# An attention stage with weight loads, output-weight splits, q/k turns and the value products of two tile pairs moved in the schedule

## The chip, the cores and the metric

The kernel runs on one core of one Trainium2 chip. The metric is the device time of one execution in microseconds (us); lower is better. TensorE (PE) multiplies, VectorE (DVE), ScalarE (ACT) and GpSimd (POOL) work on tiles, and SyncE (SP) issues DMAs, as ScalarE's queue also does.

## The reference, cut to what matters

Two layers on a sequence of 1024 tokens of width 1024, float32. The first is stick-breaking attention with 8 heads of 128, the second an HGRN2 recurrence. The change touches the first alone:

```python
def stick_breaking_layer(h, norm_gain, w_in, q_gain, k_gain, w_out):
    u = rms_norm(h, norm_gain)
    q, k, v, gate = jnp.split(u @ w_in, 4, axis=-1)
    q = rms_norm(split_heads(q, SB_HEADS), q_gain)
    k = rms_norm(split_heads(k, SB_HEADS), k_gain)
    o = merge_heads(stick_breaking_attention(q, k, split_heads(v, SB_HEADS)))
    return (o * jax.nn.silu(gate)) @ w_out
```

In the attention, the weight of key s for query t is beta(t,s) times the product of 1 - beta(t,j) over the keys j between s and t, where beta is a sigmoid of the scaled score.

## The kernel before, in words

**Exact products.** Every float32 operand of a matmul is split into an upper part (a copy that ScalarE makes) and a lower part (a subtraction, on VectorE). One product is three matmuls (`matmul_exact`, lines 25 to 30).

**Heads and steps.** While head h is attended to, head h+1 is projected. A head is one call of `step`, in each engine's program, with USES = 10 steps i: in steps 0 to 7 a projection of 128 tokens to q, k and v (128x384, 8 row blocks kt of three matmuls each), in steps 8 and 9 the two halves of the gate (128x512, again 8 row blocks). Heads 0 to 5 follow the plan `PLAIN` (line 348), a table of what an engine does "before", in "mid" and "after" the projection of step i. Heads 1 to 4 are two passes of a hardware loop over two heads each; heads 6 and 7 have plans of their own (`SQUEEZED`, `LAST`).

**What a plain head does.** Its eight query tiles are taken in the order 4, 5, 6, 7, 2, 3, 0, 1; k counts them, and k = 2m and 2m + 1 make pair m.

- "scores" (before step k): PE multiplies q by k (`scores`, line 1188), ScalarE makes two sigmoids of each piece (lines 740 and 742), VectorE runs the scan over them (line 923), multiplies (line 927) and turns the result within 32x32 blocks (`flip`, line 934).
- SyncE stores the flipped weights to DRAM and reads two quarters back (`carry`, line 593); ScalarE's queue issues the other two quarters ("read", in mid of step k + 1, line 757).
- "settle" (before step k + 2): ScalarE copies the upper part of the weights that came back (line 771), VectorE subtracts the lower part (line 973). The two halves of `wt_hi` and `wt_lo` hold one pair, so a settle of the next pair waits until PE has finished the value products of the pair before (line 770).
- "outputs" (after steps 3, 5, 7 and 9): PE multiplies pair 0, 1, 2 and 3 by the values (`outputs`, line 1239, which waits for the lower parts), and VectorE multiplies them by the gate (line 990).

**The projection's own chain.** ScalarE copies the projected tile (line 832), VectorE sums its squares (line 1049), GpSimd makes the inverse norm and scales the key (lines 1123 to 1135), and PE turns q and k of two tiles in steps 3, 5, 7 and 9, ahead of row block kt = 2 (`turn_qk`, line 1177; the place is in line 1316). ScalarE and VectorE split what was turned (lines 820 to 822 and 1029 to 1031). After the gate's halves ScalarE makes a sigmoid (line 796) and VectorE multiplies (line 998).

**Loads and splits on the side.** At the end of step 9, behind the second gate sigmoid, ScalarE's queue issues three loads of weights of 512 KB for head h + 3 (line 858). In heads 1 to 4 two rows of the output weights are split in four halves: SyncE loads a half (line 265), ScalarE copies its upper part (line 274), VectorE subtracts the lower part at the end of steps 0, 1, 5 and 6 (lines 282 and 1067), and SyncE stores both (line 290), in between its carries (`SPLITS_AFTER`, line 382). SyncE also stores the gated outputs of the head before, behind the first carry (line 613). Each engine and each queue goes through its program in order.

Of the kernel before, what the change touches and what calls it, by code (L numbers as in the profile page):

```python
# [259 lines left out]
def flat(t):  # L260

    return t[:, :, :].rearrange("p a b -> p (a b)")
# [16 lines left out]
                   ACT.Copy).then_inc(link["w_hi_made"], 1)  # L279


def split_half_lo(dve, m_in, link, group, j):

    _, cols = split_rows(j)
    dve.wait_ge(link["w_hi_made"], group * 4 + j + 1)
    dve.tensor_tensor(flat(m_in[0])[:, cols].bitcast(F32R), flat(m_in[0])[:, cols], flat(m_in[1])[:, cols],
                      ALU.subtract).then_inc(link["w_lo_made"], 1)


# [35 lines left out]
def build_attention(nc, c, small_inputs, x, gain, stage, m_in, link, w_in, w_out, ut_hi, ut_lo,  # L325
# [13 lines left out]
    def unit_blocks(i, u):  # L339

        if i == 4:
# [3 lines left out]
    PAIRS = TILES // 2  # L345

    FIRST = {"before": {}, "mid": {}, "after": {}}
    PLAIN = {"before": {k: ([("settle", 0, k - 2)] if k >= 2 else []) +
                        ([("scores", 0, k)] if k < TILES else []) for k in range(USES)},
             "mid": {k: [("read", 0, k - 1)] for k in range(1, TILES + 1)},  # L350
             "after": {k: [("outputs", 0, (k - 3) // 2)] for k in range(3, USES, 2)}}
    SQUEEZED = {"before": {0: [("scores", 0, 0), ("scores", 0, 1)],
                           1: [("turn", 0, 0), ("turn", 0, 1), ("scores", 0, 2), ("scores", 0, 3)],
                           2: [("turn", 0, 2), ("turn", 0, 3), ("scores", 0, 4)],
# [25 lines left out]
    GATE_EARLY = IN_ORDER[:6] + [("gate", 0), ("qkv", 6), ("qkv", 7), ("gate", 1)]  # L380
    SPLIT_AT = [0, 1, 5, 6]
    SPLITS_AFTER = {0: ("store", 0), 1: ("store", 1), 3: ("load", 2), 4: ("load", 3), 5: ("store", 2), 6: ("store", 3)}
    QUARTER = P // 4
    CARRIED = HEADS - 2

    with ExitStack() as ctx:
# [192 lines left out]
        def _(sp):  # L579
# [10 lines left out]
                    sp.wait_ge(w_ready[p], h)  # L590
                load_columns(sp, stage, w_in, h, p).then_inc(w_loaded[p], 16)

            def carry(h, k, group):

                sp.wait_ge(flipped, TILES * h + k + 1)
                width = (tile_of(h, k) + 1) * P
                sp.dma_start(flips[k, :, 0:width], skip[k % 2][:, 0:width]).then_inc(flip_stored[k % 2], 16)
                sp.wait_ge(flip_stored[k % 2], 16 * (PAIRS * h + k // 2 + 1))
                for c in range(2):
                    if c == 1 and group is not None:  # L600
                        for i in range(2):
                            sp.wait_ge(link["w_parts_stored"][i], group * 64 + 64)
                    read_flipped(sp, h, k, c)

            def carry_all(h, b, group, previous=None):

                if group is not None:
                    for i in range(2):
                        load_raw_half(sp, m_in, w_out, link, group, i)
                for j in range(TILES):  # L610
                    carry(h, j, group if j == TILES - 1 else None)
                    if j == 0 and previous is not None:
                        store(previous, 1 - b)
                    if group is not None and j in SPLITS_AFTER:
                        what, part = SPLITS_AFTER[j]
                        if what == "load":
                            load_raw_half(sp, m_in, w_out, link, group, part)
                        else:
                            store_half(sp, m_in, w_out, link, group, part)

            def store(h, b):
                sp.wait_ge(o_gated, PAIRS * h + PAIRS)
# [29 lines left out]
            for layer in range(2):  # L652
                sp.dma_start(c["logits"][:, layer, :],
                             small_inputs["logits"][layer].rearrange("(h d) -> d h", d=P),
                             allow_slow_non_contiguous=True).then_inc(small_loaded, 16)
            carry_all(0, 0, None)
            with sp.Fori(0, 2) as pair:
                for b in (1, 0):
                    carry_all(pair * 2 + 2 - b, b, pair * 2 + 1 - b, pair * 2 + 1 - b)
            carry_all(HEADS - 3, 1, None, HEADS - 4)  # L660
            store(HEADS - 3, 1)
            for k in range(2):
                load_mixed_early(sp, m_in, mixed, link, k)
# [11 lines left out]
        def _(act):  # L675
# [8 lines left out]
            def load(h, p):  # L684

                act.wait_ge(w_ready[p], h)
                load_columns(act, stage, w_in, h, p).then_inc(w_loaded[p], 16)
# [111 lines left out]
            def step(h, b, plan, projects):  # L799
                n, nb = h + 1, 1 - b  # L800
                for i in range(USES):
# [38 lines left out]
                    if plan is FIRST and i == USES - 1:  # L840
                        for p in range(3):
                            load(2, p)
                    if plan is SQUEEZED and i == USES - 1:
                        gate_sigmoids(n, nb, i, t)
                    attend(h, b, plan, "after", i)
# [7 lines left out]
                        gate_sigmoids(n, nb, i, t)  # L853
                    if plan is PLAIN and i == 7:
                        load(h + 2, 3)
                    if plan is PLAIN and i == USES - 1 and not (isinstance(h, int) and h == HEADS - 3):
                        for p in range(3):
                            load(h + 3, p)
                    if splits_rows(h) and i in SPLIT_AT:
                        split_half_hi(act, m_in, link, h - 1, SPLIT_AT.index(i))  # L860

# [12 lines left out]
        def _(dve):  # L874
# [126 lines left out]
            def step(h, b, plan, projects):  # L1001
                n, nb = h + 1, 1 - b
                for i in range(USES):
# [59 lines left out]
                    attend(h, b, plan, "after", i)  # L1063
                    if projects and kind == "gate" and not (plan is SQUEEZED and i == USES - 1):
                        finish_gate(n, nb, i, t)
                    if splits_rows(h) and i in SPLIT_AT:
                        split_half_lo(dve, m_in, link, h - 1, SPLIT_AT.index(i))

            norm_x(0)
            split_lo_half(0, 0)  # L1070
# [10 lines left out]
        def _(pool):  # L1081
# [26 lines left out]
            def step(h, b, plan, projects):  # L1108
# [3 lines left out]
                for i in range(NAT):  # L1112
# [20 lines left out]
                    if i >= 4 or not known_first(n):  # L1133
                        pool.wait_ge(qk_turned, PAIRS * n + (i - 4) // 2 + 1)
                    pool.tensor_tensor(raw[i % 4][:, 1, :], raw[i % 4][:, 1, :], rms[:, 1:2].to_broadcast([P, P]),
                                       ALU.mult).then_inc(k_ready, 1)

            heads(pool, step)

        @block.tensor  # L1140
        def _(pe):
# [144 lines left out]
            def step(h, b, plan, projects):  # L1286
                n, nb = h + 1, 1 - b
                for i in range(USES):
# [4 lines left out]
                    if projects:  # L1293
# [19 lines left out]
                        for kt in range(KT):  # L1313
                            if known_first(n) and i < TILES and kt == KT // 2:
                                pe.wait_ge(ut_ready, 2 * i + 2)
                            if i >= 3 and i % 2 == 1 and kt == (KT - 2 if plan is SQUEEZED and i == 9 else 2):
                                turn_qk(h, (i - 3) // 2, plan)
                            if known_first(n) and i + 1 < TILES and kt == KT // 2:
                                turn_x(i + 1)
                            if kind == "qkv":  # L1320
                                rows = slice(t * P, (t + 1) * P)
                                last = matmul_exact(pe, p_proj[i % 2][:, 0:3, :].rearrange("p a b -> p (a b)"),
                                                    ut_hi[:, kt, rows], ut_lo[:, kt, rows],
                                                    w_qkv_hi[:, kt, :, :].rearrange("p a b -> p (a b)"),
                                                    w_qkv_lo[:, kt, :, :].rearrange("p a b -> p (a b)"),
                                                    kt == 0, kt == KT - 1)
                            else:
                                cols = slice(t * HALF, (t + 1) * HALF)
                                last = matmul_exact(pe, p_wide[i % 2], w_gate_hi[:, kt, :],
                                                    w_gate_lo[:, kt, :], ut_hi[:, kt, cols], ut_lo[:, kt, cols],  # L1330
                                                    kt == 0, kt == KT - 1)
                                if isinstance(n, int) and n == HEADS - 1 and i == USES - 1 and kt < KT - 1:
                                    last.then_inc(link["rows_free"], 1)
# [1125 lines left out]
```

## Time and profile before

| what | value |
|---|---|
| median of 3 runs | 1176.85 us (1174.12, 1176.85, 1177.07) |
| the profiled execution, its own time | 1174.98 us |
| its span, first to last instruction | 1173.3 us |
| granted clock of TensorE | 1.000 of full speed |
| busy share of PE, DVE, ACT, POOL | 98%, 71%, 36%, 14% |

The profile is one execution recorded by the hardware. Times count from its first instruction. Busy time is time in which an engine worked; idle time ahead of an instruction is put down to what ended it ("<-").

### The profile page before, as it was taken

How to read it: one execution, taken by the hardware profiler on the slowest of the kernel's cores; microseconds unless marked ns; L12 is line 12 of the kernel's file. 1: busy time of each engine (PE TensorE's matmuls, PEld its weight loads, DVE VectorE, ACT ScalarE, POOL GpSimd, SP SyncE). 2: the span in 40 equal slices, each digit the busy share in tenths (PEclk: the TensorE clock that was granted, in tenths of full speed). 3: DMA queues.
4: the chain of work that ended last, by engine and by line, in shares of the span. 5: the costliest groups of instructions: out<-in, count | busy, mean ns of one | idle time of the engine just before them, and what ended most of it. 6: DMA issues, size and time to landing. Idle time of an engine off the chain costs nothing. (4 is left out here: it accounts for less than half of the span.)

```text
span 1173.3 us, 19984 instructions
## 1 busy us (share of the span) xinstructions
PE 1145.6 (98%) x7012; PEld 1048.3 (89%) x7012; DVE 831.4 (71%) x1636; ACT 419.7 (36%) x887; POOL 162.5 (14%) x344
## 2 busy tenths in 40 slices
PE   8999999898999999999999999999999999999998
PEld 8999989898988989888888989898999999999787
DVE  5768786858687775774444778788888888788421
ACT  5554454444444444452222222323232322222200
POOL 2413131213122231110003100000000000000000
PEclk9999999999999999999999999999999999999999
DMA  8243545455454531066632110314242421107441
GB/s 251 56 120 113 172 145 183 154 149 185 145 173 136 153 99 46 1 237 209 208 108 72 55 37 19 115 67 137 74 141 71 135 84 45 46 37 292 153 139 72
DMA packets 145214, 141.78 MB, mean 121 GB/s; under 512 B 19936, under 2 KB 117472, under 8 KB 145120
## 3 DMA queue, kind: packets, MB, share of 16 engines
q1 hardware_dynamic: 106336, 120.88, 31.5%
q10 hardware_dynamic: 38784, 19.67, 6.2%
q8 instruction: 56, 0.92, 0.3%
q14 instruction: 38, 0.31, 0.1%
HBM read 93.86 MB, written 46.66 MB: 120 GB/s over the span
## 5 line engine op out<-in xcount | busy, mean ns | idle before, releaser
L28 PE MATMUL p_proj<-w_qkv_hi,ut_hi 128*128 128x384 f32 x504 | 171.9, 341 | 0.4 <-DVE ut_lo L911 0.4
L30 PE MATMUL p_proj<-w_qkv_hi,ut_lo 128*128 128x384 f32 x504 | 169.0, 335 | 0.0
L29 PE MATMUL p_proj<-w_qkv_lo,ut_hi 128*128 128x384 f32 x504 | 168.8, 335 | 0.0
L28 PE MATMUL p_proj<-w_ig_hi,next_hi 128*128 128x256 f32 x512 | 145.5, 284 | 0.0
L29 PE MATMUL p_proj<-w_ig_lo,next_hi 128*128 128x256 f32 x512 | 143.1, 279 | 0.0
L30 PE MATMUL p_proj<-w_ig_hi,next_lo 128*128 128x256 f32 x512 | 143.0, 279 | 0.0
L28 PE MATMUL p_proj<-next_hi,w_qf_hi 128*128 128x512 f32 x282 | 113.2, 401 | 0.0
L923 DVE TENSOR_TENSOR_SCAN a_skip<-a_skip,a_diagonal 128x641 f32<-128x641 f32 (+3 forms) x64 | 86.7, 1355 | 35.1 <-ACT a_beta L742 30.5
L30 PE MATMUL p_proj<-next_hi,w_qf_lo 128*128 128x512 f32 x282 | 110.1, 390 | 0.0
L29 PE MATMUL p_proj<-next_lo,w_qf_hi 128*128 128x512 f32 x282 | 109.9, 390 | 0.0
L28 PEld LDWEIGHTS p_proj<-w_ig_hi,next_hi 128*128 128x128 f32 x512 | 96.2, 188 | 0.0
L29 PEld LDWEIGHTS p_proj<-w_ig_lo,next_hi 128*128 128x128 f32 x512 | 96.2, 188 | 0.0
L30 PEld LDWEIGHTS p_proj<-w_ig_hi,next_lo 128*128 128x128 f32 x512 | 96.0, 188 | 0.0
L28 PEld LDWEIGHTS p_proj<-w_qkv_hi,ut_hi 128*128 128x128 f32 x504 | 94.8, 188 | 1.4 <-issue 0.7
L29 PEld LDWEIGHTS p_proj<-w_qkv_lo,ut_hi 128*128 128x128 f32 x504 | 94.8, 188 | 0.7
L30 PEld LDWEIGHTS p_proj<-w_qkv_hi,ut_lo 128*128 128x128 f32 x504 | 94.6, 188 | 0.0
L832 ACT ACTIVATE a_raw<-p_proj 128x384 f32<-128x384 f32 x64 | 31.6, 495 | 115.7 <-PE p_proj L30 82.9
L30 PEld LDWEIGHTS p_proj<-next_hi,w_qf_lo 128*128 128x128 f32 x282 | 52.9, 188 | 11.6
L1123 POOL TENSOR_TENSOR a_mean_sq<-a_sum_sq,head_eps 128x2 f32<-128x2 f32 x64 | 12.8, 199 | 359.2 <-DVE a_sum_sq L1049 359.2
L29 PEld LDWEIGHTS p_proj<-next_lo,w_qf_hi 128*128 128x128 f32 x282 | 53.1, 188 | 10.0
L28 PEld LDWEIGHTS p_proj<-next_hi,w_qf_hi 128*128 128x128 f32 x282 | 53.1, 188 | 9.9
L2221 POOL TENSOR_TENSOR g_sum_eps<-g_sum_sq,head_eps 128x8 f32<-128x8 f32 x8 | 1.6, 202 | 429.4 <-ACT g_k_turned L1842 429.4
(258 smaller groups left out, 2790.3 us busy)
## 6 DMA issues: line engine op xcount, KB each, us to landing
stage<-in_hg_w_in_dram SPq DMA_DIRECT2D x32, 512.0 KB, 4.6
stage<-in_sb_w_in_dram ACTq DMA_DIRECT2D x24, 512.0 KB, 5.3
w_out_hi_scratch<-m_in SPq DMA_DIRECT2D x32, 256.0 KB, 2.1
w_out_lo_scratch<-m_in SPq DMA_DIRECT2D x32, 256.0 KB, 2.5
m_in<-mixed_scratch SPq DMA_DIRECT2D x12, 448.0 KB, 6.0
a_gated<-in_x_dram SPq DMA_DIRECT2D x8, 512.0 KB, 3.9
m_in<-in_sb_w_out_dram SPq DMA_DIRECT2D x16, 256.0 KB, 3.4
ut_hi<-w_out_hi_scratch SPq DMA_DIRECT2D x8, 512.0 KB, 8.1
```

Of the source, the lines that this page charges most:

```text
L28: pe.matmul(out, w_hi, m_hi, start=start, stop=False, skip_group_check=True)
L29: pe.matmul(out, w_hi, m_lo, start=False, stop=False, skip_group_check=True)
L30: return pe.matmul(out, w_lo, m_hi, start=False, stop=stop, skip_group_check=True)
L832: act.activation(raw[t % 4][:, :, :], p_proj[i % 2][:, 0:3, :], ACT.Copy).then_inc(raw_ready, 1)
L923: dve.tensor_tensor_scan(chain, chain, diagonal[:, SEQ - width:SEQ + 1][:, ::-1], 0.0, ALU.mult, ALU.add).then_inc(scan_done, 1)
L1123: pool.tensor_tensor(mean_sq[i % 2][:, :], sum_sq[i % 2][:, :], c["head_eps"][:, 0:2], ALU.add).then_inc(mean_ready, 1)
L2221: pool.tensor_tensor(sum_eps[:, :], sum_sq[:, :], c["head_eps"][:, :], ALU.add).then_inc(rms_ready, 1)
```

## The change

- The three weight loads on ScalarE's queue in step 9 of a plain head stand ahead of the second gate sigmoid instead of behind it.
- The lower parts of the output weights are subtracted on GpSimd, behind the key scaling of steps 0, 1, 5 and 6.
- In plain heads the turn of q and k stands ahead of row block 5 instead of 2.
- The value products of pairs 0 and 1 move from the end of steps 3 and 5 into the middle of the projections of steps 4 and 6, ahead of row block 4; the settles of k = 2 and k = 4 move behind them.
- SyncE's loop over heads is written out. The store of the head before moves from behind the first carry to behind the fifth; the first two halves of the raw output weights for the next head are loaded at the end of a head, and the wait for the stored parts moves from inside the eighth carry to behind it.

```diff
-def split_half_lo(dve, m_in, link, group, j):
+def split_half_lo(eng, m_in, link, group, j):
...
-    PLAIN = {"before": {k: ([("settle", 0, k - 2)] if k >= 2 else []) +
+    LATE = (4, 6)
+    PLAIN = {"before": {k: ([("settle", 0, k - 2)] if k >= 2 and k not in LATE else []) +
                         ([("scores", 0, k)] if k < TILES else []) for k in range(USES)},
-             "mid": {k: [("read", 0, k - 1)] for k in range(1, TILES + 1)},
-             "after": {k: [("outputs", 0, (k - 3) // 2)] for k in range(3, USES, 2)}}
+             "mid": {k: [("read", 0, k - 1)] +
+                        ([("outputs", 0, k // 2 - 2), ("settle", 0, k - 2)] if k in LATE else [])
+                     for k in range(1, TILES + 1)},
+             "after": {k: [("outputs", 0, (k - 3) // 2)] for k in (7, 9)}}
...
+    TURN_AT = 5
+    STORE_AT = 4
...
-            def carry(h, k, group):
+            def carry(h, k):
...
                 for c in range(2):
-                    if c == 1 and group is not None:
-                        for i in range(2):
-                            sp.wait_ge(link["w_parts_stored"][i], group * 64 + 64)
                     read_flipped(sp, h, k, c)
-            def carry_all(h, b, group, previous=None):
...
+            def carry_all(h, b):
+
+                group = h - 1
+                for k in range(TILES):
+                    carry(h, k)
+                    if k == STORE_AT and h >= 1:
+                        store(h - 1, 1 - b)
+                    if 0 <= group < 4 and k in SPLITS_AFTER:
+                        what, part = SPLITS_AFTER[k]
                         if what == "load":
                             load_raw_half(sp, m_in, w_out, link, group, part)
                         else:
                             store_half(sp, m_in, w_out, link, group, part)
+                if 0 <= group < 4:
+                    for i in range(2):
+                        sp.wait_ge(link["w_parts_stored"][i], group * 64 + 64)
+                if group + 1 < 4:
+                    for i in range(2):
+                        load_raw_half(sp, m_in, w_out, link, group + 1, i)
...
+            for h in range(CARRIED):
+                carry_all(h, h % 2)
...
+                    if plan is PLAIN and i == USES - 1 and not (isinstance(h, int) and h == HEADS - 3):
+                        for p in range(3):
+                            load(h + 3, p)
                     if plan is SQUEEZED and i == USES - 1:
                         gate_sigmoids(n, nb, i, t)
...
-                    if plan is PLAIN and i == USES - 1 and not (isinstance(h, int) and h == HEADS - 3):
-                        for p in range(3):
-                            load(h + 3, p)
...
-                    if splits_rows(h) and i in SPLIT_AT:
-                        split_half_lo(dve, m_in, link, h - 1, SPLIT_AT.index(i))
...
                     pool.tensor_tensor(raw[i % 4][:, 1, :], raw[i % 4][:, 1, :], rms[:, 1:2].to_broadcast([P, P]),
                                        ALU.mult).then_inc(k_ready, 1)
+                    if splits_rows(h) and i in SPLIT_AT:
+                        split_half_lo(pool, m_in, link, h - 1, SPLIT_AT.index(i))
...
-                            if i >= 3 and i % 2 == 1 and kt == (KT - 2 if plan is SQUEEZED and i == 9 else 2):
+                            if i >= 3 and i % 2 == 1 and kt == (KT - 2 if plan is SQUEEZED and i == 9 else
+                                                            TURN_AT if plan is PLAIN else 2):
                                 turn_qk(h, (i - 3) // 2, plan)
...
+                            if kt == KT // 2:
+                                attend(h, b, plan, "mid", i)
```

## Rows read from the trace of the kernel before

**Rows 1.** The page: busy us, share of the span, instructions of each engine.

```profile
PE 1145.6 (98%) x7012; PEld 1048.3 (89%) x7012; DVE 831.4 (71%) x1636; ACT 419.7 (36%) x887; POOL 162.5 (14%) x344
```

**Rows 2.** Waits of PE: who waited for whom; us in total, times, longest.

```profile
PE a_p_o L28 <- DVE a_wt_lo L973: 12.2, 9, 1.7
PE a_p_turn L1184 <- POOL a_raw L1135: 4.6, 4, 1.3
...
PE p_pair L1202 <- ACT a_beta L742: 1.1, 1, 1.1
```

**Rows 3.** Timeline of PE, heads 0, 4, 5: start, duration, idle before [us, releaser].

```profile
100.91 0.39 PE L28 MATMUL a_p_o<-a_wt_hi,a_v_hi 128*128 128x256 f32 x1 [1.32 <-DVE a_wt_lo L973]
...
335.76 0.50 PE L1202 MATMUL p_pair<-a_kt_hi,a_qt_hi 128*128 128x512 f32 x1 [1.10 <-ACT a_beta L742]
...
342.91 0.39 PE L28 MATMUL a_p_o<-a_wt_hi,a_v_hi 128*128 128x256 f32 x1 [1.57 <-DVE a_wt_lo L973]
...
352.77 0.33 PE L1184 MATMUL a_p_turn<-ident,a_raw 128*128 128x128 f32 x1 [0.99 <-POOL a_raw L1135]
...
358.26 0.39 PE L28 MATMUL a_p_o<-a_wt_hi,a_v_hi 128*128 128x256 f32 x1 [1.69 <-DVE a_wt_lo L973]
...
420.27 0.39 PE L28 MATMUL a_p_o<-a_wt_hi,a_v_hi 128*128 128x256 f32 x1 [1.50 <-DVE a_wt_lo L973]
```

**Rows 4.** Timeline of ACT and its queue, start of head 4 and two settles.

```profile
317.66 0.60 ACT L796 ACTIVATE a_gated<-p_proj 128x512 f32<-128x512 f32 x1 [3.34 <-PE p_proj L30]
317.87 2.63 ACTq L246 DMA_DIRECT2D stage<-in_sb_w_in_dram  x3
320.83 0.58 ACT L740 ACTIVATE a_skip<-p_pair,a_inv_rms 128x384 f32<-128x384 f32 x1 [2.56 <-issue]
...
333.81 0.74 ACT L771 ACTIVATE a_wt_hi<-a_beta 128x640 fp32r<-128x640 f32 x1 [1.81 <-issue]
...
355.82 1.06 ACT L771 ACTIVATE a_wt_hi<-a_beta 128x1024 fp32r<-128x1024 f32 x1 [2.96 <-DMA a_beta<-flips_scratch]
```

**Rows 5.** Timeline of DVE: splits and scans of head 4, a scan of head 5.

```profile
326.81 0.68 DVE L286 TENSOR_TENSOR m_in<-m_in 128x512 fp32r<-128x512 f32 x1
327.42 1.75 DVE L923 TENSOR_TENSOR_SCAN a_skip<-a_skip,a_diagonal 128x769 f32<-128x769 f32 x1
...
368.30 0.68 DVE L973 TENSOR_TENSOR a_wt_lo<-a_beta,a_wt_hi 128x512 fp32r<-128x512 f32 x1
...
405.96 2.29 DVE L923 TENSOR_TENSOR_SCAN a_skip<-a_skip,a_diagonal 128x1025 f32<-128x1025 f32 x1
```

**Rows 6.** Timeline of SP's queue around the second flip of head 4.

```profile
330.88 0.36 SPq L623 DMA_DIRECT2D mixed_scratch<-a_gated  x1
331.35 0.37 SPq L295 DMA_DIRECT2D w_out_hi_scratch<-m_in  x1
...
332.31 1.12 SPq L597 DMA_DIRECT2D flips_scratch<-a_skip  x1
337.15 0.81 SPq L560 DMA_DIRECT2D a_beta<-flips_scratch  x2
```

**Rows 7.** Timeline of PE, head 4: scores of step 6, projection, pair 2.

```profile
361.17 0.28 PE L1202 MATMUL p_pair<-a_kt_hi,a_qt_hi 128*128 128x128 f32 x1
...
361.50 0.39 PE L28 MATMUL p_proj<-w_qkv_hi,ut_hi 128*128 128x384 f32 x1
...
362.60 0.33 PE L28 MATMUL p_proj<-w_qkv_hi,ut_hi 128*128 128x384 f32 x1
...
370.68 0.28 PE L28 MATMUL a_p_o<-a_wt_hi,a_v_hi 128*128 128x256 f32 x1
```

**Rows 8.** POOL: two rows of its timeline; L1135 by source (ns min/median/max).

```profile
326.55 0.20 POOL L1123 TENSOR_TENSOR a_mean_sq<-a_sum_sq,head_eps 128x2 f32<-128x2 f32 x1 [18.63 <-DVE a_sum_sq L1049]
...
405.99 2.45 POOL L1135 TENSOR_TENSOR a_raw<-a_raw,a_inv_rms 128x128 f32<-128x128 f32 x1
...
L1135 POOL TENSOR_TENSOR a_raw<-a_raw,a_inv_rms x64: 394/401/2452, 21.1 to 514.5; 128x128 f32<-128x128 f32 x64
```

More of the change, by code:

```diff
@@ L279, in split_half_hi @@
                    ACT.Copy).then_inc(link["w_hi_made"], 1)
-def split_half_lo(dve, m_in, link, group, j):
+def split_half_lo(eng, m_in, link, group, j):
     _, cols = split_rows(j)
-    dve.wait_ge(link["w_hi_made"], group * 4 + j + 1)
-    dve.tensor_tensor(flat(m_in[0])[:, cols].bitcast(F32R), flat(m_in[0])[:, cols], flat(m_in[1])[:, cols],
+    eng.wait_ge(link["w_hi_made"], group * 4 + j + 1)
+    eng.tensor_tensor(flat(m_in[0])[:, cols].bitcast(F32R), flat(m_in[0])[:, cols], flat(m_in[1])[:, cols],
                       ALU.subtract).then_inc(link["w_lo_made"], 1)
@@ L599, in carry @@
                 for c in range(2):
-                    if c == 1 and group is not None:
-                        for i in range(2):
-                            sp.wait_ge(link["w_parts_stored"][i], group * 64 + 64)
                     read_flipped(sp, h, k, c)
-            def carry_all(h, b, group, previous=None):
[L607 to L615, printed above, removed]
+            def carry_all(h, b):
[6 more added lines that the diff above has]
+                        what, part = SPLITS_AFTER[k]
                         if what == "load":
@@ L655, in _ @@
                              allow_slow_non_contiguous=True).then_inc(small_loaded, 16)
[L656 to L660, printed above, removed]
+            for h in range(CARRIED):
+                carry_all(h, h % 2)
             store(HEADS - 3, 1)
```

## The prediction, made before the result was known

> **What bounds the kernel now.** I began with the busy shares of the page: TensorE (PE) is busy for 1145.6 of 1173.3 us [rows 1], so no edit that leaves the matmuls alone can save more than PE's idle time, and the only question is which of that idle time it reaches. The waits, cut to PE, answer it [rows 2]: 12.2 us in 9 waits of the value products (L28 on a_p_o) for the lower parts of the turned weights (L973), 4.6 us in 4 waits of the q/k turn (L1184) for GpSimd's scaled keys (L1135), and 1.1 us in one wait of a score product (L1202). They sum to 17.9 us. All fall in the heads with the plain plan: head 0 has one of 1.32 us, head 5 one of 1.50, head 4 has 1.10 + 1.57 + 0.99 + 1.69 = 5.35 us [rows 3]; the remaining 17.9 - 1.32 - 1.50 - 5.35 = 9.7 us lie in heads 1 to 3, 3.2 each. The value products that wait are those of pairs 0 and 1; pairs 2 and 3 do not appear.
>
> Why they wait is read in head 4, engine by engine. PE's transit is fixed; the other path is a chain: scores, ScalarE sigmoids, VectorE scan, flip, SyncE store and reads back, ScalarE copy (settle, L771), VectorE lower part (L973), value products. ScalarE runs in order, so a settle that waits for its reads also holds the next sigmoids: at 333.81 the settle ends an idle stretch, and at 355.82 it has waited 2.96 us for the reads of the flipped weights [rows 4]. Four delays of the chain are visible. Three weight loads are issued between the second gate sigmoid (317.66) and the head's first sigmoids (320.83), and the issue takes 2.63 us [rows 4]. A 0.68 us split of the output weights (L286) stands directly ahead of a scan on VectorE [rows 5]. The store of the previous head and the stores of the split output weights are issued just before the second flip, whose store then takes from 332.31 to 337.15 until its reads start, 4.8 us [rows 6]. And a settle stands ahead of the fourth and sixth scores' sigmoids.
>
> **Value products in mid, settles with them.** No work is added: the same products run, in steps 4 and 6 half a projection later. For pair 1 that is the score product of step 6, 361.50 - 361.17 = 0.33 us, and four of eight row blocks; two take 362.60 - 361.50 = 1.10 us, so four 2.2 [rows 7]. PE thus asks for the lower parts 2.5 us later; for pair 0 the scores ahead are wider, so at least as much. The longest wait, 1.69 us, fits inside. But one wait removed makes PE earlier at the next: what counts is the sum of a head's waits up to pair 1. With no other help, 5.35 - 2.5 = 2.85 us would stay in head 4, 3 x (3.2 - 2.5) = 2.1 in heads 1 to 3, nothing in heads 0 and 5: 4.9 us in all.
>
> **Turns at row block 5.** The turn comes 9 matmuls later; six take 1.10 us, so 1.6 us [rows 7], more than the longest turn wait seen (0.99 in head 4 [rows 3]; 4.6 over four [rows 2]). PE also reaches the turn earlier once pair 0 stops waiting; that is part of the 4.9 us above. The copies behind it run 1.6 us later; their first readers are in the next head's scores, or behind a later projection, so I price that at zero, and at the same 1.6 us in step 9 if ScalarE had no slack there.
>
> **Loads ahead of the second gate sigmoid.** ScalarE was idle 3.34 us before that sigmoid [rows 4]. The issue (2.63 us) now lies there, but the turn of step 9 also moves, by 9 gate matmuls (over 1.6 us, about 2), so the copies and the loads together overrun the idle time by some 2 + 2.6 - 3.3 = 1.3 us. The gate sigmoid is late by that, and VectorE's gate product too; the PE bank it frees is needed only a projection later. The first sigmoids gain 2.6 - 1.3 = 1.3 us. Bounds: 0 to 2.6; I take 1.3, from the two rows themselves. The loads also land earlier and leave the first flip's store a free queue.
>
> **SyncE.** The store of the previous head (issued at 330.88 [rows 6]) moves behind the fifth flip, the wait for the stored parts behind the eighth, with the next pair of raw loads. The second flip's store no longer has 512 KB ahead of it. Its 4.8 us could fall to nothing better than PE needs; I take 1.5 us in head 4, from 0 to 2.4 (half, as half of the bytes ahead go). The written-out loop adds no instruction per head.
>
> **Lower parts on GpSimd.** VectorE loses 16 splits of 0.68 us, 10.9 us; one ahead of the second scan is on the chain, so 0.7 us per head 1 to 4. The trace has no GpSimd subtraction of 128x512. From below: the 128x128 product takes 0.40 us in the median and the 128x2 sum 0.20 [rows 8], that is 0.20 us for 126 columns, so 0.20 + 510 x 0.0016 = 1.0 us. From above: one 128x128 product took 2.45 us [rows 8]; it started with a 2.29 us scan on VectorE and ended 0.19 us after it [rows 5], so GpSimd made no progress beside that scan. Hence 1.0 to 1.0 + 2.3 = 3.3 us; I take 1.5, as the median product, 0.40, lies at its shortest, 0.39 [rows 8]. Behind it on GpSimd is the next tile's key scaling, a projection away. Behind it on SyncE, which waits for the part before it stores it, is the second flip: this is the added wait. It ends when GpSimd has done its first tile and the split, about when the second flip is ready; I charge 0.5 us per head, from 0 to 2.3.
>
> The Trainium skill ("GPSIMD Engine Reference", section Engine selection) speaks against the move: elementwise work on two inputs belongs on VectorE and is about twice as slow on GpSimd. Its factor on VectorE's 0.68 us would be an estimate of 1.4 us for one split, and by it the sum above would stay as it is. The same page (Key points) says that GpSimd shares its SBUF interfaces with VectorE instructions that have two SBUF inputs. By that the 2.45 us row agrees.
>
> **The sum.** Per head 1 to 4 the chain gains 1.3 + 0.7 - 0.5 = 1.5 us, in head 4 1.5 more, against 0.7 and 2.85 us left: nothing would stay on average. Since a head's several waits do not shrink evenly, I leave 0.5 us in each of four heads, 2 us. 17.9 - 2 = 15.9 us go. Nothing on the output projection and the second layer changes, where PE is as full; so the gain reaches the end. The profiled execution took 1174.98 us, which gives 1159.1. The median of the three runs is 1.9 us above it; they spread over 3 us, so I add half: 1160.0 us.
>
> **Rivals.** (a) *The waits come back in part.* Either the chain gains nothing (4.9 us stay: 1174.98 - 13.0 = 1162, 1163 with the offset) or the GpSimd split is at its upper end and holds SyncE: 4.9 + 4 x 2.3 = 14.1 us stay, 3.8 go, 1171 to 1172. For: the 2.45 us row. Against: it is the longest of 64 with a median of 0.40 [rows 8], and GpSimd's chain for a tile is over long before the next. Chance 0.24, most near 1163 to 1167.
> (b) *Pair 2 becomes the late one.* Its lower part was ready at 368.30 + 0.68 = 368.98 and PE came at 370.68 [rows 5, 7], a slack of 1.7 us. If PE comes 5.35 us sooner in head 4 and 3.2 in heads 1 to 3 and that part does not, 3.65 + 3 x 1.5 = 8.2 us of waits appear there; 9.7 us go, 1165 to 1167. Against: its settle follows PE's own products and raw copies, and VectorE has lost two 0.7 us splits ahead of it. Chance 0.1.
> (c) *Slower: SyncE held by GpSimd.* Store of the lower part, second flip, settle, sigmoids, all in order behind one GpSimd instruction. To lose 3.5 us the waits must grow to 21.4, so 4.9 + 4d = 21.4: d over 4.1 us a head, a split near 5 us, twice the longest GpSimd row. At d = 5 it is 1174.98 - 17.9 + 24.9 = 1182. Chance 0.04.
> (d) *The loads do not get ahead.* If their wait or the later turn pushes the gate sigmoid by the whole 2.6 us, that gain is 0; the other edits leave about 4.9 us: 1163, inside (a).
>
> **How the numbers follow.** The forecast has 0.62, its own range 1156 to 1163: all 17.9 gone from the profiled time is 1157, less a run below it; 4.9 left is 1163. With (a) and (b) the range is 1156 to 1169, which leaves out the upper end of (a) and (c). A measurement of this kernel tells 0.3%, 3.5 us, from no change. Forecast, (b) and nearly all of (a) are faster by more than that: 0.88; within it 0.07; slower 0.05.
>
> **What would show it.** In the waits of PE after: a_p_o for L973 under 2 us in all instead of 12.2, the turn for L1135 near 0, no new line over 2 us. On ScalarE: the three loads before the second gate sigmoid and the first sigmoids about 1.3 us sooner after the head's first scores. On GpSimd: 16 subtractions of 1 to 2 us. On SyncE: the second flip's store to its reads near 3 us. Wrong would be: waits of pair 2, GpSimd subtractions over 3 us with SyncE idle on them, or PE's idle time gone but the span not shorter.

## The result, and the profile of the changed kernel

The changed kernel takes 1170.93 us (median of 10 runs, 1169.16 to 1173.47) against 1177.19 us of the kernel before (10 runs, 1174.12 to 1179.30): ratio 0.9944 [0.9933, 0.9956]. It is faster, as forecast, but by 6.3 us, not 17, and outside the range. The profiled execution took 1173.11 us, so it is one of the longer ones of its kernel, as the profiled one of before was one of the shorter; between these two only 1.9 us lie. Part of that is chance: in this execution the granted clock also fell between 12 and 20 us (0.95 and 0.62 in two stretches of 4 us), ahead of anything that the change touches and in no other trace of this case, and head 0 starts 1.6 us later than in the trace of before. From the first scores of head 0 to those of head 6 it takes 377.1 us against 380.6.

The page of the changed kernel, its span and the busy shares, which answer to [rows 1]:

```profile
span 1171.4 us, 19851 instructions
...
PE 1147.8 (98%) x7012; PEld 1052.1 (90%) x7012; DVE 830.2 (71%) x1620; ACT 418.1 (36%) x887; POOL 181.3 (15%) x360
```

VectorE has lost 16 instructions and GpSimd has gained them. GpSimd is busy 18.8 us longer, VectorE only 1.2 us less, though 16 splits of 0.68 us should have freed 10.9: something else on VectorE became longer (the last section has it). PE is also 2.2 us longer busy with the same 7012 matmuls. Its waits in the heads of the attention (60 to 450 us), which answer to [rows 2] (total, times, longest):

```profile
PE a_p_o L28 <- DVE a_wt_lo L976: 12.5, 10, 3.0
PE a_p_turn L1187 <- POOL a_raw L1136: 0.5, 1, 0.5
PE p_pair L1205 <- ACT a_beta L745: 0.4, 1, 0.4
```

The turn and the scores hardly wait any more (4.6 and 1.1 us before). The value products wait as long as before, 12.5 us, but elsewhere. PE's timeline, as in [rows 3], four of the ten (start, duration, [idle before, releaser]):

```profile
189.85 0.39 PE L28 MATMUL a_p_o<-a_wt_hi,a_v_hi 128*128 128x256 f32 x1 [1.39 <-DVE a_wt_lo L976]
...
293.15 0.39 PE L28 MATMUL a_p_o<-a_wt_hi,a_v_hi 128*128 128x256 f32 x1 [1.89 <-DVE a_wt_lo L976]
...
317.64 0.39 PE L28 MATMUL a_p_o<-a_wt_hi,a_v_hi 128*128 128x256 f32 x1 [1.52 <-DVE a_wt_lo L976]
...
357.85 0.58 PE L28 MATMUL a_p_o<-a_wt_hi,a_v_hi 128*128 128x256 f32 x1 [2.98 <-DVE a_wt_lo L976]
```

Pair 0 never waits now. Pair 1 does in heads 0 to 4 (0.37, 1.14, 1.47, 1.89, 2.98 us), and pair 3, which never did, in heads 1 to 4 (189.85 and 317.64 above are two of its four waits; 1.39, 1.21, 1.52 and 0.33 us). The longest wait has a price of its own. The stretches around it (us, busy PE, PEld, DVE, ACT, POOL with their counts, granted TensorE clock, DMA share, GB/s):

```profile
352.00:356.00 4.00, 2.87 (x18) 2.55 (x16) 1.28 (x7) 0.58 (x1) 1.43 (x4) 1.00 0.52 142
356.00:360.00 4.00, 2.15 (x10) 2.15 (x11) 3.36 (x4) 4.00 (x9) 0.00 (x0) 0.62 0.59 187
360.00:364.00 4.00, 4.00 (x20) 4.00 (x20) 3.86 (x13) 1.14 (x4) 2.12 (x5) 0.53 0.44 154
364.00:368.00 4.00, 4.00 (x26) 4.00 (x25) 2.95 (x10) 2.17 (x5) 1.82 (x3) 1.00 0.53 183
```

After PE had stood still for 2.98 us the granted clock fell to 0.53 of full speed, close to the lower of its two levels (1.2 against 2.4 GHz), and came back by 364. The 24 value products behind the wait took 5.38 us from first to last in place of 3.07 before (from 358.26 there): 2.3 us on top of the 2.98. This fall and the one at the start together cover PE's longer busy time.

**SyncE is what waits.** It must wait for each split part before it stores it. Its waits for the split, in the same stretch of the changed kernel and, in the second fence, of the kernel before:

```profile
SPq L295 <- POOL m_in L286: 23.2, 14, 3.4
```

```profile
SPq L295 <- DVE m_in L286: 3.3, 4, 0.9
```

Twenty microseconds more, in 14 of the 16 splits. How long the split itself takes (ns min/median/max), by its source line in the changed kernel; the VectorE row is the same operation in the second layer:

```profile
L286 POOL TENSOR_TENSOR m_in<-m_in x16: 1285/1466/3048, 137.9 to 369.1; 128x512 fp32r<-128x512 f32 x16
L286 DVE TENSOR_TENSOR m_in<-m_in x16: 681/690/694, 754.8 to 956.7; 128x512 fp32r<-128x512 f32 x16
```

How one such wait arises is seen at the third flip of head 4, the flip behind the one of [rows 6]. VectorE's timeline, then GpSimd's, then SyncE's queue:

```profile
333.32 2.04 DVE L926 TENSOR_TENSOR_SCAN a_skip<-a_skip,a_diagonal 128x897 f32<-128x897 f32 x1
335.40 1.11 DVE L930 TENSOR_TENSOR a_beta<-a_beta,a_skip 128x896 f32<-128x896 f32 x1
336.54 1.11 DVE L937 STREAM_TRANSPOSE a_skip<-a_beta 128x896 f32<-128x896 f32 x1
```

```profile
333.44 2.12 POOL L1136 TENSOR_TENSOR a_raw<-a_raw,a_inv_rms 128x128 f32<-128x128 f32 x1
335.52 2.14 POOL L286 TENSOR_TENSOR m_in<-m_in 128x512 fp32r<-128x512 f32 x1
```

```profile
337.69 0.36 SPq L295 DMA_DIRECT2D w_out_hi_scratch<-m_in  x1
338.09 0.43 SPq L295 DMA_DIRECT2D w_out_lo_scratch<-m_in  x1
338.57 0.46 SPq L602 DMA_DIRECT2D flips_scratch<-a_skip  x1
341.57 0.80 SPq L565 DMA_DIRECT2D a_beta<-flips_scratch  x2
```

GpSimd's key product begins with VectorE's scan and ends 0.2 us behind it: 2.12 us instead of 0.40, as the 2.45 us row of [rows 8] had done. Only then the split starts. It ends at 337.66; SyncE issues its two stores, and the flip that VectorE had finished at 337.65 is stored at 338.57, 0.92 us late.

The second flip of the same head, the one of [rows 6], takes 3.1 us from its store to its reads, not 4.8:

```profile
331.68 0.33 SPq L602 DMA_DIRECT2D flips_scratch<-a_skip  x1
334.80 0.80 SPq L565 DMA_DIRECT2D a_beta<-flips_scratch  x2
```

Measured in the same way, as the time from the end of a flip on VectorE to its store, four flips of a head can stand behind a split. Us in heads 1 to 4 of the changed kernel:

| flip | head 1 | head 2 | head 3 | head 4 |
|---|---|---|---|---|
| second | 1.05 | 0.03 | 1.54 | 0.03 |
| third | 0.03 | 0.91 | 0.03 | 0.92 |
| seventh | 1.72 | 1.83 | 1.72 | 1.71 |
| eighth | 0.14 | 1.66 | 1.62 | 1.57 |

Most of it lies at the seventh and eighth flips. Their splits took only 1.3 to 1.7 us; they came late: on GpSimd they stand behind the key scaling of the tile. About 0.9 us of a hold is the issue of the two stores.

**Why pair 3 is late.** Head 1, SyncE's queue, then ScalarE, then VectorE:

```profile
177.41 0.36 SPq L295 DMA_DIRECT2D w_out_hi_scratch<-m_in  x1
177.81 0.43 SPq L295 DMA_DIRECT2D w_out_lo_scratch<-m_in  x1
178.29 0.51 SPq L602 DMA_DIRECT2D flips_scratch<-a_skip  x1
183.30 0.80 SPq L565 DMA_DIRECT2D a_beta<-flips_scratch  x2
```

```profile
184.27 2.96 ACT L685 ACTIVATE w_qkv_hi<-stage 128x1024 fp32r<-128x1024 f32 x3 [5.38 <-DMA flips_scratch<-a_skip]
```

```profile
189.38 0.42 DVE L976 TENSOR_TENSOR a_wt_lo<-a_beta,a_wt_hi 128x256 fp32r<-128x256 f32 x1
```

The last flip is stored behind the last split's stores (0.14 us after its end here, 1.6 to 1.7 us in heads 2 to 4) and read only at 183.30. ScalarE issues half of these reads in its own order, so it stands 5.38 us, and behind it stand the three copies of the next weights, VectorE's lower parts of them (to 188.8) and only then the lower part that pair 3 needs.

ScalarE at the start of head 4, which answers to [rows 4]:

```profile
316.81 0.38 ACTq L246 DMA_DIRECT2D stage<-in_sb_w_in_dram  x1
...
317.36 0.60 ACT L799 ACTIVATE a_gated<-p_proj 128x512 f32<-128x512 f32 x1 [0.92 <-DVE w_qkv_lo L884]
...
319.38 0.58 ACT L743 ACTIVATE a_skip<-p_pair,a_inv_rms 128x384 f32<-128x384 f32 x1 [1.42 <-PE p_pair L1209]
```

The loads are ahead of the second gate sigmoid, and the first sigmoids wait for PE's scores and no longer for the issue of loads (2.56 us before).

### The profile page after: what moved, and what is told of

Same layout as the page of the kernel before. It is cut to its first block and busy times, and to the rows that moved or that the text cites. A ratio compares the mean times of both kernels' runs of the same rounds, so it can differ in the third digit from the quotient of the medians.

```text
span 1171.4 us, 19851 instructions
## 1 busy us (share of the span) xinstructions
PE 1147.8 (98%) x7012; PEld 1052.1 (90%) x7012; DVE 830.2 (71%) x1620; ACT 418.1 (36%) x887; POOL 181.3 (15%) x360
## 5 line engine op out<-in xcount | busy, mean ns | idle before, releaser
L774 ACT ACTIVATE a_wt_hi<-a_beta 128x640 fp32r<-128x640 f32 (+7 forms) x48 | 32.9, 685 | 94.4 <-issue 39.6
```

The costliest lines, as they stand in the source:

```text
L774: act.activation(slot_of(wt_hi, h, k), flipped_blocks(h, k), ACT.Copy).then_inc(wt_hi_ready, Z_UNITS[tile_of(h, k)])
```

## The experiments

Theory: the split on GpSimd is the loss; it holds SyncE, and with it the flips. Rivals: the loss lies in another edit that does not do what it should, or GpSimd's split slows VectorE's own work and SyncE's wait is only its shadow. A is the changed kernel, V the same with the split back on VectorE. The medians are of 4 to 12 executions; the kernel before had medians of 1177.35, 1177.86 and 1177.42 us beside the three groups of four.

**1. V: the split back on VectorE.**

```diff
                                        ALU.mult).then_inc(k_ready, 1)
-                    if splits_rows(h) and i in SPLIT_AT:
-                        split_half_lo(pool, m_in, link, h - 1, SPLIT_AT.index(i))
...
                         finish_gate(n, nb, i, t)
+                    if splits_rows(h) and i in SPLIT_AT:
+                        split_half_lo(dve, m_in, link, h - 1, SPLIT_AT.index(i))
```

> The changed kernel with the lower parts of the output weights back on VectorE, all else kept. Theory G (the GpSimd split ends late, holds SyncE's next flip store and slows VectorE beside it): SyncE's waits for the split fall from 23 us to under 5, PE's 13.3 us of waits in the attention fall to under 6, no stretch at the lower clock: 1162 to 1165 us. Rival O (what is left comes from the new order itself: the fifth flip's store beside the fourth's reads, and the last flip's reads ahead of the weight copies on ScalarE): PE's waits stay above 10 us, 1169 to 1172. A split of 0.68 us is back on VectorE's chain, which under both adds up to 0.7 us per head 1 to 4.

Measured: 1160.64 us (1158.32 to 1162.85), ratio 0.9857 [0.9837, 0.9876]. PE's waits and SyncE's:

```profile
PE a_p_o L28 <- DVE a_wt_lo L976: 5.5, 6, 2.3
```

```profile
SPq L295 <- DVE m_in L286: 1.3, 2, 0.6
```

One edit of the change costs 10.3 us (1170.93 - 1160.64), a little more than the theory expected. PE's waits fall from 13.4 to 5.5 us, and the fall of the clock in head 4 (2.3 us) goes too: 10.2 us. Between the two profiled executions heads 0 to 5 differ by 10.6 us (377.1 and 366.5).

**2. A, with each split's store one carry later.** The split stays on GpSimd and has a whole flip's time to end before SyncE asks for it.

```diff
-    SPLITS_AFTER = {0: ("store", 0), 1: ("store", 1), 3: ("load", 2), 4: ("load", 3), 5: ("store", 2), 6: ("store", 3)}
+    SPLITS_AFTER = {1: ("store", 0), 2: ("store", 1), 3: ("load", 2), 4: ("load", 3), 6: ("store", 2), 7: ("store", 3)}
```

> The changed kernel with the four stores of the split output weights one carry later on SyncE (behind carries 1, 2, 6 and 7 instead of 0, 1, 5 and 6); the split stays on GpSimd. It takes away the hold of the flip stores, not GpSimd's contention with VectorE. Theory G with the hold as the main cost: 1162 to 1166, the last pair's waits (4.5 us) gone. Theory G with the contention as the main cost: 1168 to 1170, VectorE's long products (1.9 us where 1.1 is usual) stay and so do the waits. Rival O: 1169 to 1172.

Measured: 1162.16 us (1160.50 to 1164.06), ratio 0.9877 [0.9860, 0.9895]. SyncE no longer waits for a split at all, while the splits are as long as in A (1.29 to 3.01 us). PE's waits:

```profile
PE a_p_o L28 <- DVE a_wt_lo L976: 5.7, 5, 2.2
PE p_pair L1205 <- ACT a_beta L745: 0.9, 1, 0.9
```

8.8 of the 10.3 us come back with the queue alone. In head 1 the copy of the second flip (settle) starts 18.19 us after the head's first scores; in V it is 18.23, in A 19.90. There it is the hold.

It is not all of the loss. In heads 2 and 4 the second flip was not held in A either, and its copy stays later in run 2 than in V (19.72 and 19.76 us against 18.42 and 19.18), because the flip itself ends later on VectorE: 13.3 us after the head's first scores in A and in run 2, 12.3 in V. Pair 1's waits in heads 1 to 4 are 7.5 us in A, 4.8 in run 2 and 1.9 in V. Pair 3's are 4.5, 0 and 2.8: run 2, with its later stores, has none of the waits of pair 3 that V still has. So its total is level with V's by another sum. It also waits anew at the end of three heads, 6.5 us in all, until the stored parts have landed.

**3. A, with the loads back behind the second gate sigmoid.**

```diff
-                    if plan is PLAIN and i == USES - 1 and not (isinstance(h, int) and h == HEADS - 3):
-                        for p in range(3):
-                            load(h + 3, p)
...
                         load(h + 2, 3)
+                    if plan is PLAIN and i == USES - 1 and not (isinstance(h, int) and h == HEADS - 3):
+                        for p in range(3):
+                            load(h + 3, p)
```

> The changed kernel with the three weight loads back behind the second gate sigmoid. If the move is worth the 1.3 us a head that the traces of before and after show on the first scan (4.20 to 2.84 us behind the head's first scores in head 1), and the chain to pair 1 is what PE waits for, then 1.3 us come back in each of heads 1 to 4: 1174 to 1177. If SyncE's hold hides the gain of the loads anyway, as theory G has it, no difference: 1169 to 1172.

Measured: 1172.05 us (1169.57 to 1175.82), ratio 0.9954 [0.9938, 0.9969]: its interval overlaps that of A. PE's waits are 15.8 us. While SyncE is held, the loads' move is worth 1 us that cannot be told from none.

**4. The kernel before, with the split on GpSimd and nothing else.** The edit is the reverse of the first one, on the kernel before.

> The kernel before with the split on GpSimd as its only edit. Theory G: SyncE waits over 15 us for the split, the second flip's store is a microsecond late in heads 1 to 4, PE waits 0.5 to 1.5 us more per head, partly given back by 0.7 us less on VectorE: 1178 to 1182. Rival O: the split is hidden, 1175 to 1178.

Measured: 1179.95 us (1176.12 to 1184.71), ratio 1.0014 [1.0001, 1.0027]: slower, by less than a single comparison of this kernel tells. Its waits in SyncE's queue and of PE:

```profile
SPq L295 <- POOL m_in L286: 16.7, 10, 2.7
```

```profile
PE a_p_o L28 <- DVE a_wt_lo L973: 16.2, 11, 2.7
PE a_p_turn L1184 <- POOL a_raw L1133: 5.1, 5, 1.3
```

The value products wait 4.0 us longer than in [rows 2]. How long the splits take here (ns min/median/max):

```profile
L286 POOL TENSOR_TENSOR m_in<-m_in x16: 1279/1382/1604, 141.7 to 378.2; 128x512 fp32r<-128x512 f32 x16
```

None is stretched to 2 or 3 us as in A, and SyncE is held for 16.7 us all the same: for the hold it is enough that the splits come late. In the old order it costs less (2.5 us) than in the new, where it cancels a gain.

**5 to 8. V, with one of the other edits undone each time.** Run 5: the loads back, by the diff of run 3. The others:

```diff
 run 6
-    TURN_AT = 5
+    TURN_AT = 2
 run 7
-    LATE = (4, 6)
-    PLAIN = {"before": {k: ([("settle", 0, k - 2)] if k >= 2 and k not in LATE else []) +
+    PLAIN = {"before": {k: ([("settle", 0, k - 2)] if k >= 2 else []) +
...
-                        ([("outputs", 0, k // 2 - 2), ("settle", 0, k - 2)] if k in LATE else [])
...
-             "after": {k: [("outputs", 0, (k - 3) // 2)] for k in (7, 9)}}
+             "after": {k: [("outputs", 0, (k - 3) // 2)] for k in range(3, USES, 2)}}
 run 8
-    STORE_AT = 4
+    STORE_AT = 0
```

> The kernel with the split on VectorE (e1) and the three weight loads back behind the second gate sigmoid. If the loads' move had no effect in e3 only because SyncE's hold hid it, it shows here: the first scan 1.3 us later in heads 1, 2 and 4, PE's waits 3 to 5 us more than e1's 5.5: 1163 to 1166. If the loads' issue time is off the path to pair 1 altogether, 1160 to 1162.

> e1 with the turn of q and k back at row block 2. If the turn's waits were a term of their own, about 1 us comes back in each of heads 1 to 4: 1164 to 1166. If they were only the same lateness that the value products show later in the head, PE waits at the turn instead of at pair 1, and less than 2 us come back: 1160 to 1163. Earlier loads and copies in step 9 could give 0.5 us back to ScalarE.

> e1 with the value products of pairs 0 and 1 and their settles back at the end of steps 3 and 5. By the forecast's step PE asks 2.5 us earlier and that much less lateness is covered: e1's chain to pair 1 ends at 35.7 to 36.6 us behind the head's first scores, PE would come at 34.5, so 1.2 to 2 us of waits per head in heads 0 to 5, less what the earlier settles shorten: 1167 to 1171. If the other edits have shortened the chain enough by themselves: 1160 to 1163.

> e1 with the store of the previous head back behind the first carry. If its 512 KB ahead of the second flip cost what I took for them, the second flip's store lands 1 to 2 us later in heads 1 to 5, and PE's waits grow by 3 to 6 us: 1163 to 1166. If the second flip's reads come late for another reason (ScalarE issues half of them behind its sigmoids), no difference: 1159 to 1162.

| V with ... undone | us (range) | ratio to before | against V, us |
|---|---|---|---|
| the loads ahead | 1165.86 (1162.39 to 1167.73) | 0.9894 [0.9870, 0.9918] | +5.2 |
| the later turns | 1160.71 (1158.72 to 1162.56) | 0.9858 [0.9834, 0.9881] | +0.1 |
| the products in mid | 1172.76 (1170.57 to 1175.75) | 0.9959 [0.9944, 0.9974] | +12.1 |
| the late store | 1162.21 (1161.08 to 1163.90) | 0.9868 [0.9846, 0.9891] | +1.6 |

The products in mid are the change. Undone, PE waits for them again (run 7):

```profile
PE a_p_o L28 <- DVE a_wt_lo L973: 15.7, 7, 2.9
```

The waits of PE in run 7 are 16.7 us, 11.2 more than in V, and every one of its ten executions had a mean clock under 1.

With the loads back (run 5) the time is 5.2 us longer, but PE's waits are only 7.2 us, 1.7 more than in V and not the 3 to 5 that were expected:

```profile
PE a_p_o L28 <- DVE a_wt_lo L976: 6.7, 7, 3.1
```

The rest is the clock. After the wait of 3.1 us, in head 4, the granted clock was 0.62 and 0.52 in two stretches of 4 us. Of the six executions of run 5 the two with a mean clock of 1.000 took 1162.39 and 1162.69 us, the four with less 1165.27 to 1167.73. So the loads' own worth in V is about 2 us, and a fall of the clock in most executions brings the rest.

The later turns are worth nothing: with them undone the turn waits 0.7 us once, where it waited 4.6 us in four waits before. Those 4.6 us went with the other edits. The store's 1.6 us lie inside the spread; with it back, the second flip of heads 1 to 4 takes 0.1 to 1.0 us longer from its store to its reads.

**9. A, with ScalarE's reads of the last flip behind the three weight copies.**

```diff
-                     for k in range(1, TILES + 1)},
-             "after": {k: [("outputs", 0, (k - 3) // 2)] for k in (7, 9)}}
+                     for k in range(1, TILES)},
+             "after": {7: [("outputs", 0, 2)], 8: [("read", 0, 7)], 9: [("outputs", 0, 3)]}}
```

> The change as it stands, with one step of ScalarE moved: its reads of the last flip, which in step 8 stand ahead of the three weight copies of the next head but one, stand behind them. Theory: the waits of the last pair of value products (1.4, 1.2, 1.5 and 0.3 us in the changed kernel) come from ScalarE standing 3.5 to 5.4 us at those reads, until the last flip's store has landed, with the weight copies, the weight's lower parts on VectorE and the finish of the gate all behind it. Then those four waits go and the time is 1166 to 1168 us, while the waits of pair 1 (1.1, 1.5, 1.9, 3.0 us), which come from SyncE held by the GpSimd split, stay. Rival: the last pair is late because its own flips are stored late; then the reads, now issued later, leave the waits where they are and the time is 1170 to 1174 us.

Measured: 1165.16 us (1162.69 to 1166.65), ratio 0.9902 [0.9887, 0.9917], a little below the theory's stretch and far from the rival's. Head 1 on ScalarE:

```profile
176.57 2.94 ACT L685 ACTIVATE w_qkv_hi<-stage 128x1024 fp32r<-128x1024 f32 x3
181.61 0.84 ACTq L565 DMA_DIRECT2D a_beta<-flips_scratch  x2
```

The copies no longer wait, although the flip is still late and SyncE still waits 19.7 us for splits. None of pair 3's four waits is left; pair 1's are (six waits of the value products, 6.9 us, the longest 2.2, and the clock stays at 1.000). So A's loss shows in two places: at pair 1, and at pair 3 through ScalarE standing at the reads of the last flip.

**10 and 11. V with that move; and with the turns back at row block 2 as well.**

> The same move of the reads, with the output weight's lower parts back on VectorE (the version that took 1160.6 us, in which the longest wait left is one of 2.3 us at the last pair of head 4). Theory: that wait goes and the time is 1158 to 1159.5 us. Rival: the reads issued behind the copies come later in the heads where the last flip was in time, so that the last pair waits there instead: 1160 to 1163 us.

> The same as the run before, and the turns back at row block 2. By the run with the turns alone put back (1160.7 against 1160.6 us) the turns are worth nothing with the output weight's lower parts on VectorE: expected within 1 us of the run before, 1157.5 to 1160 us. A rival is that the turns matter once the last pair no longer waits: then 1.5 us slower.

Measured: 1157.52 us (1156.90 to 1161.01), ratio 0.9840 [0.9825, 0.9854], and 1156.51 us (1156.03 to 1158.06), ratio 0.9829 [0.9815, 0.9842]. In run 10 the wait of 2.28 us at the last pair of head 4 is gone, as the theory had it. Run 11 is the fastest kernel of the study, 20.9 us under the kernel before and 14.4 under the change, though its lead over run 10 lies within both intervals. All that PE waits in its attention heads:

```profile
PE a_p_turn L1187 <- POOL a_raw L1138: 0.7, 1, 0.7
PE a_p_o L28 <- DVE a_wt_lo L976: 0.5, 1, 0.5
```

**12. Run 2 with that move: GpSimd without the hold.**

> The lower parts on GpSimd, each split's store one carry later (1162.2 us by itself), and the reads behind the weight copies. If the hold of SyncE and the reads are the whole loss, this is level with the version that has the parts on VectorE or better by what VectorE is spared: 1158 to 1160.5 us. If the GpSimd split also slows VectorE's own products beside it by enough to count, it stays at 1161 to 1163 us.

Measured: 1165.30 us (1161.22 to 1166.22), ratio 0.9889 [0.9873, 0.9905]: above both expectations, 7.8 us slower than run 10, and no faster than run 2. PE's waits at the value products:

```profile
PE a_p_o L28 <- DVE a_wt_lo L976: 7.7, 6, 2.6
```

Here the rival shows. VectorE's second flip of head 4 in run 12, GpSimd beside it, and the same product in run 10:

```profile
322.35 1.97 DVE L926 TENSOR_TENSOR_SCAN a_skip<-a_skip,a_diagonal 128x769 f32<-128x769 f32 x1 [0.99 <-ACT a_beta L745]
324.35 1.87 DVE L930 TENSOR_TENSOR a_beta<-a_beta,a_skip 128x768 f32<-128x768 f32 x1
```

```profile
322.66 2.74 POOL L286 TENSOR_TENSOR m_in<-m_in 128x512 fp32r<-128x512 f32 x1
```

```profile
318.93 1.12 DVE L930 TENSOR_TENSOR a_beta<-a_beta,a_skip 128x768 f32<-128x768 f32 x1
```

With the split beside it the product takes 1.87 us, not 1.12, and the flip ends 0.96 us later after the head's first scores (13.27 against 12.31); pair 1 then waits 2.26 us in head 4 and 2.59 in head 3. So GpSimd's split costs more than the hold.

How much more, these runs do not settle. Run 2 has the same late flips, and its pair 3 did not wait, so the move of the reads had nothing to give it back. Its waits are 6.6 us, run 12's 8.8, and in the profiled executions the clock falls once in run 2 and twice in run 12. Where they part is not in the engines' work: in head 4 both store the fourth flip 27.81 us after the head's first scores and issue its reads at 30.4, and its copy starts at 35.56 in run 2 and at 36.31 in run 12:

```profile
347.56 1.06 ACT L774 ACTIVATE a_wt_hi<-a_beta 128x1024 fp32r<-128x1024 f32 x1 [2.73 <-issue]
```

```profile
350.27 1.06 ACT L774 ACTIVATE a_wt_hi<-a_beta 128x1024 fp32r<-128x1024 f32 x1 [3.50 <-issue]
```

From the issue of these reads to the copy it took 4.4 us in V, 5.1 in run 2, 5.9 in run 12 and 6.3 in A, where this makes 1.9 of the 2.8 us by which the lower part for pair 1 of head 4 is later than in V. Why they land so differently stays open. Runs 2 and 12 also store the splits later, and no run has that with the split on VectorE; so the 7.8 us are not shown to be VectorE's slowing alone.

## Why the prediction was wrong

**The step that failed is "Lower parts on GpSimd", and in it the added wait: "I charge 0.5 us per head, from 0 to 2.3".** Its queue was named rightly (SyncE, the flip behind the stores). What it left out was three other flips per head, and that VectorE would pay instead of gain.
- The split's duration was the small error: 1.5 us taken, 1.47 measured in the median, 1.29 to 3.05 in all, inside the bounds of 1.0 to 3.3. The Trainium skill's factor ("GPSIMD Engine Reference", section Engine selection) had given an estimate of 1.4 us, and its verdict on the move is borne out by run 1.
- One of four flips was counted. For that one, the second, the price was about right: it was held 0.66 us in the mean of heads 1 to 4, where 0.5 was charged. But the splits of steps 1, 5 and 6 are stored ahead of the third, seventh and eighth flips, which were held up to 1.8 us. SyncE waited 23.2 us, 5.8 in each of four heads; the late eighth flip became pair 3's waits, which no rival named. Rival (b) had the mechanism (a later pair becomes the late one) at pair 2, where a wait of 0.19 us was seen.
- When the split starts was not priced. I argued that its end falls about when the second flip is ready. On GpSimd it stands behind the key scaling, and in A it starts 1.4 to 5.1 us later after the head's first scores than on VectorE in V (part of that is A's own lateness). No run has GpSimd split at an earlier place, so start and duration are not separated by a run.
- The 0.7 us per head that VectorE was to gain did not come in heads 2 and 4: there the second flip ends 0.96 us later than in V. The 2.45 us row of [rows 8], set aside as the longest of 64, shows GpSimd beside a scan of VectorE, and that is where the new order puts some of its work: six of the sixteen splits took 2.0 to 3.05 us, and two key products 2.12. The Trainium skill says of GpSimd that it shares its SBUF interfaces with VectorE and contends with VectorE's instructions on two SBUF inputs (same page, Key points); the 2.12 us key product agrees, and VectorE's own 1.87 us product says that VectorE pays too, a term that the sum did not have.

Rival (a) at its upper end, a split that holds SyncE for 1171 to 1172 us, gave the number that came, in part by luck: it put 2.3 us a head at the second flip, where 0.66 was measured, and the rest came from the other flips, VectorE's slower products and the fall of the clock. My argument against it was a median; the question was what stands beside the instruction where it is put.

**The rest of the sum held in its total, less so in its terms.** V, all edits but this one, took 1160.64 us against the 1160.0 forecast, in which the GpSimd step counted only +0.2 us a head. Some of that is luck: in V's trace PE still waits 5.5 us where 2 were left, and all five of V's executions had a mean clock of 1.000, while many of the kernel before had 0.997 to 0.999, so the medians also hold falls of the clock that no step counted. Step by step, each undone from V:
- "Value products in mid": 17.9 - 4.9 = 13 us expected with the turns, 12.1 measured alone, with 11.2 us more of PE's waits. Pair 0 never waits in V; with the edit undone it waits once, and pair 1 in every plain head.
- "Turns at row block 5": right that the turn's waits vanish, wrong that the edit does it; 0.1 us.
- "Loads ahead": 1.3 us a head, 5.2 in four; measured 5.2 in V, an agreement that is luck: about 2 us are the waits, the rest is the clock, which no term had. The first sigmoids did come 1.4 to 1.7 us sooner in heads 1 to 4. In A only 1 us showed (run 3).
- "SyncE": 1.5 us, measured 1.6, too small to be told from none.

Of what should have shown it, the line "a_p_o for L973 under 2 us" read 12.5, and the first sigmoids and the second flip's 3.1 us from store to reads read as written. The wrong sign that I named, "GpSimd subtractions over 3 us with SyncE idle on them", is literally in the trace (3.05 us), yet that split held no flip (the third of head 1), and most of the hold came from ordinary splits of 1.5 us that started late.

## What to carry to other kernels

Before an instruction goes to a slower engine, look up who waits for its result, in which queue, and what stands behind that wait in order: here 0.8 us more per split, at a later place in the program, became 20 us more of a DMA queue's waiting and 10 us of the kernel. Price it from rows in which the new engine runs beside what it will run beside, the worst row above all, and count every use in the loop, not the first. If the move is wanted, let its consumer ask one step later; run 2 got 8.8 of the 10.3 us back with one line of a table. And where the clock can fall, compare the waits as well as the time: in run 5 an agreement to 0.1 us was made of a smaller wait and a fall of the clock.

## What was unexpected of the hardware

- GpSimd and VectorE slow each other: a 128x768 product of VectorE took 1.87 us beside a GpSimd split and 1.12 without (one of 128x896 took 2.00 in A at 143.99 and 1.11 in V), and the split beside them 2.74 to 3.05 instead of 1.29. Between 60 and 450 us VectorE's 50 products of this line took 42.8 us in place of 38.4 before, its 48 lower parts 37.9 in place of 36.3, its 50 scans 67.3 in place of 66.1: most of the reason why its busy time fell by 1.2 us when 10.9 us of work had left it.
- PE's wait of 2.98 us was followed by a granted clock of 0.62 and 0.53 in two stretches of 4 us, worth 2.3 us. All ten runs of A had a mean clock under 1 (0.996 to 0.999); all five of V had 1.000, and so had the profiled runs of 9 to 11. The length of a wait alone does not decide it: waits of 2.28 us in V and 2.19 in run 9 were not followed by a fall, one of 2.07 us in run 8 was (0.58 in the stretch behind it).
